# A hybrid decoder trunk on one core: GpSimd's scaling moved ahead of its gathers, two chunks' token sums moved to GpSimd, last query blocks in descending order

## The diff under test

Three things. Within a step, GpSimd issues the scaling of convolution tiles before the step's gather. The token sums of chunks 0 and 1 of `B` leave VectorE's steps 29 and 31 and are made by GpSimd after its 32 steps, behind waits for the convolution's reads; VectorE waits for both before it makes the rest of chunk 2. The last eight steps, two heads, take their query blocks as 3, 2, 1, 0 and no longer as 0, 1, 2, 3.

```diff
 def item(n):
     pair, r = divmod(n, 8)
-    return 2 * pair + r % 2, r // 2
+    return 2 * pair + r % 2, 3 - r // 2 if pair == 3 else r // 2
...
             gather(0)
-            for n in range(32):
-                if n % 4 >= 2 and n < 30:
-                    s = 2 * (n // 4) + n % 4
-                    pool.wait_ge(v_used, s - 1)
-                    gather(s)
-                for g, i in C_SCALED_AT.get(n, ()):
-                    tile = stg[:, (2 * g + i) % 4, :]
-                    pool.wait_ge(conv_added, C_ADDS.index((g, "c2" if i else "c11" if g == 5 else "c12")) + 1)
-                    pool.tensor_tensor(tile, tile, rstd[:], ALU.mult).then_inc(conv_scaled, 1)
-
             def token_sums(X, XS, c):
...
+            for n in range(32):
+                for g, i in C_SCALED_AT.get(n, ()):
+                    tile = stg[:, (2 * g + i) % 4, :]
+                    pool.wait_ge(conv_added, C_ADDS.index((g, "c2" if i else "c11" if g == 5 else "c12")) + 1)
+                    pool.tensor_tensor(tile, tile, rstd[:], ALU.mult).then_inc(conv_scaled, 1)
+                if n % 4 >= 2 and n < 30:
+                    s = 2 * (n // 4) + n % 4
+                    pool.wait_ge(v_used, s - 1)
+                    gather(s)
+            pool.wait_ge(conv_prod, conv_done_at(5, "P3"))
+            pool.wait_ge(conv_read, 4)
+            token_sums(B, XT_AB, 0)
+            pool.wait_ge(v_used, 15)
+            pool.wait_ge(conv_read, 8)
+            token_sums(B, XT_AB, 1)
...
-                elif n == 29:
-                    dve.wait_ge(conv_prod, conv_done_at(5, "P3"))
-                    token_sums(B, XT_AB, 0, xt_ready)
-                elif n == 31:
-                    dve.wait_ge(v_used, 15)
-                    token_sums(B, XT_AB, 1, xt_ready)
...
             dve.wait_ge(sy_ready, 1)
+            dve.wait_ge(xt_ready, 2)
             token_sums(B, XT_AB, 2, xt_ready, TP - TH, TH)
```

## The computation

```python
def _conv_mla_mixer(a, conv_prev, cos, sin, w_in, conv_w, ...):
    hc, gc, gb, cq, ckv, kpe = _split_last(a @ w_in, (CONV_W, CONV_W, CONV_W, Q_RANK, KV_RANK, ROPE_DIM))
    up = jnp.concatenate([conv_prev, gc * hc], axis=1)
    conv = conv_w[0] * up[:, 0:t]
    for k in range(1, CONV_K):
        conv = conv + conv_w[k] * up[:, k:k + t]
    y_conv = gb * conv
    ...
    o_lat = attend(q_lat, q_pe, ckv, kpe)       # causal for the prompt, paged cache for the samples
    y_att = jnp.einsum('bthr,rhv->bthv', o_lat, w_uv).reshape(b, t, N_HEADS * V_DIM)
    y = jnp.concatenate([y_conv, y_att], axis=-1) @ w_out
```

## Baseline

| | before |
|---|---|
| median of 3 runs | 1493.66 us (1492.53 to 1494.95) |
| profiled execution's span | 1490.6 us |
| TensorE busy | 1455.9 us (98%) |
| VectorE busy | 1046.2 us (70%) |
| GpSimd busy | 134.6 us (9%) |
| chain that ended last, by engine | PE 92%, DVE 5%, POOL 1%, issue 1% |

### One profiled run, no edit

One profiled execution on the slowest core, in us unless ns is written; L12 is line 12 of the kernel. 1 busy time (PEld: TensorE's weight loads), 2 busy tenths in 40 slices (PEclk: granted clock), 3 DMA queues, 4 the chain that ended last, 5 costly groups with the idle time before them and its releaser, 6 DMA issues.

```text
span 1490.6 us, 19048 instructions
## 1 busy us (share of the span) xinstructions
PE 1455.9 (98%) x6992; PEld 1165.8 (78%) x6992; DVE 1046.2 (70%) x2121; ACT 292.0 (20%) x628; POOL 134.6 (9%) x142
## 2 busy tenths in 40 slices
PE   8999998999999999999999999999999999999997
PEld 6756665688888888888887878788888888888885
DVE  3667677787776766766848777787766767767847
ACT  4143322121001011011224320121011011011234
POOL 1125535000000000000100002200000000000100
PEclk9999999899999999999999999999999999999998
DMA  7358776222222222222222221122222222222201
GB/s 274 107 169 262 241 220 230 96 85 85 86 85 73 73 82 85 85 86 100 85 89 86 70 72 57 60 85 85 85 85 86 85 78 71 79 84 100 85 29 60
DMA packets 41853, 154.25 MB, mean 103 GB/s; under 512 B 6881, under 2 KB 21634, under 8 KB 28962
## 3 DMA queue, kind: packets, MB, share of 16 engines
q1 hardware_dynamic: 36642, 136.27, 26.4%
q0 software_dynamic: 5120, 16.78, 3.6%
HBM read 150.01 MB, written 3.02 MB: 103 GB/s over the span
## 4 chain that ended last, share of the span: by engine, by line
PE 92%; DVE 5%; POOL 1%; issue 1%; ACT 0%; DMA 0%; DVEq 0%; SPq 0%
PE psum L692 71%; PE psum L662 7%; PE psum L855 4%; PE psum L939 2%; PE psum L1047 1%; PE psum L989 1%; PE psum L786 1%; POOL arena L570 1%; PE psum L1082 1%; PE psum L647 1%; PE psum L1056 0%; PE psum L1004 0%; PE psum L903 0%; POOL arena L606 0%; PE psum L1132 0%
## 5 line engine op out<-in xcount | busy, mean ns | idle before, releaser
L692 PE MATMUL psum<-arena 128*128 128x272 f32 x2016 | 482.2, 395 | 0.0
L692 PEld LDWEIGHTS psum<-arena 128*128 128x128 f32 x2016 | 384.8, 191 | 79.7 <-DVEq L1508 0.2
L1512 DVE TENSOR_TENSOR arena<-psum,arena 128x272 f32<-128x272 f32 x564 | 249.0, 441 | 242.7 <-PE psum L692 219.4
L692 PE MATMUL psum<-B,ring 128*128 128x272 f32 x736 | 185.5, 394 | 0.0
L692 PE MATMUL psum<-arena,ring 128*128 128x272 f32 x672 | 167.7, 392 | 0.0
L692 PEld LDWEIGHTS psum<-B,ring 128*128 128x128 f32 x736 | 139.2, 190 | 29.3 <-issue 1.3
L692 PE MATMUL psum<-A,ring 128*128 128x272 f32 x608 | 152.6, 393 | 1.6 <-DVE A L2058 1.5
L692 PEld LDWEIGHTS psum<-arena,ring 128*128 128x128 f32 x672 | 127.4, 190 | 26.0
L1189 ACT ACTIVATE arena<-psum 128x272 f32<-128x272 f32 x84 | 33.2, 396 | 542.6 <-PE psum L692 542.4
L692 PEld LDWEIGHTS psum<-A,ring 128*128 128x128 f32 x608 | 115.4, 190 | 26.1 <-DVE A L2058 1.9
L692 PE MATMUL psum<-B,arena 128*128 128x272 f32 x368 | 92.5, 392 | 0.0
(11 more groups left out here) (284 smaller groups left out, 1432.2 us busy)
## 6 DMA issues: line engine op xcount, KB each, us to landing
ring<-in_weights SPq DMA_DIRECT2D x98, 1024.0 KB, 4.8
arena<-in_keys SPq DMA_DIRECT2D x128, 144.0 KB, 2.7
h<-in_xT SPq DMA_DIRECT2D x8, 544.0 KB, 6.8
out_yT<-A SPq DMA_DIRECT2D x16, 136.0 KB, 1.9
arena<-in_attw SPq DMA_DIRECT2D x1, 1536.0 KB, 17.5
arena<-in_wuq SPq DMA_DIRECT2D x1, 1216.0 KB, 14.3
arena<-in_pemb SPq DMA_DIRECT2D x2, 544.0 KB, 5.8
ring<-in_weights SPq DMA_DIRECT2D x2, 512.0 KB, 5.5
```

The costliest lines, as they stand in the source:

```text
L692: end = pe.matmul(bank(g, n), lhs[:, c, :], x(c), start=c == 0, stop=c == 3)
L1512: ins = dve.tensor_tensor(out, bank(g, n), more, ALU.add)
```

## A guess before measuring

The prediction took TensorE as nearly always busy, losing time to VectorE, which stands behind GpSimd. Terms 2 + 4 + 3 - 2 = 7 us come off the end, giving 1486.5 us, between 1481 and 1492.

## Measured

New time over old: 1.0022, so close to no change.

| | before | after |
|---|---|---|
| median | 1492.89 us (1490.72 to 1495.28, 17 runs) | 1496.61 us (1491.74 to 1500.07, 17 runs) |
| ratio | | 1.0022, 95% interval 1.0015 to 1.003 |
| profiled execution's span | 1490.6 us | 1489.9 us |

The change made the kernel 0.22% slower. The profiled execution of the changed kernel was the quickest of its 17 (1491.74 us, mean granted clock 0.991; the others had 0.988 to 0.990). Its trace shows where the waits are, but less of the loss than the median: its span is 0.7 us shorter than that of the kernel before.

A forecast was written before the change was run, and what follows sets the result against it.

The forecast's parts named there:

- VectorE's waits for GpSimd's scaling: Multiplications that begin and end a convolution column: most of VectorE's 10.2 us of waits should go with scaling ahead of gathers.
- VectorE's first waits: VectorE's first two waits on GpSimd: only about 2 us gained at the end, since TensorE ran on through them.
- TensorE's last gap: TensorE's transposes waiting 5.7 us for VectorE's normalised probabilities: shrinks to 1 or 2 us, counted as 4 us gained.
- the slow clock: Behind TensorE's 5.7 us gap: part of some 5 us lost to it comes back, counted as 3 us gained.
- GpSimd's work holding VectorE up and for later gathers: GpSimd's work can hold VectorE up and last gathers start about 2 us later: 2 us taken off the gain.
- The rival of the prediction: Delayed last gathers keep gap and slow clock while eight GpSimd operations stall VectorE: about 1497 us; chances 0.11 same, 0.07 slower.

## Looking back

### Why the prediction was wrong

**The cause.** The change makes GpSimd's scaling run beside VectorE's weight sums, and TensorE waits for those. A weight sum of 512 columns took 1.87 us beside a scaling and 0.69 us without one. TensorE stood idle 0.68 and 2.30 us for them near 203 and 228 us, and 0.47 us near 178, where it had run on before. Two runs show it: with the gathers put ahead of the scaling again, the rest of the change kept, the time fell from 1.0022 to 0.999 of the kernel before; and with everything of the change kept but VectorE's weight sums moved ahead of the adds that release the scaling, it fell to 0.9968. The second run moves no work between engines. In the profiled executions the mixer, from its first score product to the norm behind it, took 196.1 us before, 197.5 us after the change, and 195.5 and 194.6 us in these two kernels.

**Where the prediction was right.** VectorE's waits for GpSimd's scaling, 6.0 and 4.2 us, did go. The prediction counted them at about 2 us only, since TensorE ran on through the first two of them. That came out: in the kernel before TensorE waited 1.8 us for copies (L1832) that VectorE reached late behind these waits,

```profile
PE psum L939 <- DVE arena L1832: 1.8, 2, 1.2
```

and after the change it does not (with the gathers ahead again it waits 1.6 us there). That TensorE was nearly always busy, and that a GpSimd multiplication can hold VectorE up, was seen too: the prediction quoted 1.35 us for 32 columns beside a scaling.

**The steps that failed.** The prediction's sum was 7 us of gain: 2 us for VectorE's first waits, 4 us for TensorE's last gap, 3 us for the slow clock behind it, less 2 us for GpSimd's work holding VectorE up and for later gathers. Measured was a loss, the medians 3.7 us apart. By size most of the miss is in the 4 and 3 us, of which hardly anything came (below); they failed without the collision too, for with the gathers ahead again the gain was some 1 us and not 7. What turned a small gain into a loss is the collision, which had its place in the 2 us taken off.

That term gives no account of which VectorE instructions the scaling would meet, nor of whether TensorE waits for what they make. A wait of 4.2 us for GpSimd contained 2.6 us of scaling, done while VectorE stood still and TensorE ran on. Taking away the wait does not take away the scaling; it moves it beside the next VectorE instructions. There it cost 1.2 us twice, in each of three columns, and the second time on the operand that TensorE needed next: 3.5 us of idle TensorE and, in the profiled execution, 1.3 us of slower products behind the longest gap. A wait of VectorE that cost TensorE 1.8 us was exchanged for a shorter delay of VectorE that cost TensorE 3.5 us.

The price stood in the trace of the kernel before, where a scaling and a weight sum met at 122.8 us, and again at 144.9 us, without a gap of TensorE:

```profile
122.83 1.34 POOL L606 TENSOR_TENSOR arena<-arena,rstd 128x544 f32<-128x544 f32 x1 [0.71 <-DVEq L1780]
122.84 1.88 DVE L1764 TENSOR_TENSOR arena<-ring 128x512 f32<-128x512 f32 x1
```

The Trainium skill, page "SBUF — State Buffer", section "SBUF: two separate sides", says that VectorE and GpSimd share one pair of ports as an exclusive lock, held for a whole instruction, also against a VectorE instruction with two SBUF inputs when GpSimd reads SBUF. The trace agrees: an add of 272 columns that began with a scaling of 1.34 us ended 0.3 us after it (1.63 us, alone 0.44), while a VectorE add on PSUM beside a GpSimd subtraction kept its 0.29 us.

**TensorE's last gap did not shrink.** The prediction forecast that TensorE's waits for VectorE's normalised probabilities would go from 5.7 us to 1 or 2, by taking 3.5 us of token sums and a wait off VectorE. They came to 5.4 us after the change. The sums, now on GpSimd, followed a scaling without a break, and one normalisation of 256 columns ended only after both: 2.33 us (0.35 us in the kernel before), in front of a gap of 4.10 us. But that is not the whole of it. In no kernel that was run did these waits fall below 4.9 us; with ascending order again, the gathers ahead again, and the weight sums first they were

```profile
PE psum L1062 <- DVE rbuf L2009: 4.9, 2, 2.8
...
PE psum L1062 <- DVE rbuf L2009: 6.5, 2, 3.8
...
PE psum L1062 <- DVE rbuf L2009: 5.7, 3, 2.3
```

and with the token sums back on VectorE 6.1 us, where the kernel took 1.0012 of before. From 250 to 270 us VectorE was busy 18.25 of 20 us after the change and 16.60 before, time in which its instructions were held up included: it stayed the engine that TensorE waits for there. Why the waits stay in every kernel was not isolated.

**The slow clock was not given back, and came twice.** The prediction counted on 3 us of time back from it, with the last gap gone. The gap stayed, and the clock fell behind it as before (granted clock 0.83 from 260 to 280 us, before 0.75), and in the profiled execution also behind the new gap of 2.30 us (0.91 from 220 to 240 us, before 1.00), where eight products took 3.42 instead of 2.10 us. The same gap was followed by a slow clock in some traces and not in others: with the ascending order again the products behind it took 2.10 us. All 17 runs but two of the changed kernel had a mean granted clock of 0.988 or 0.989; the six with the weight sums ahead had 0.990 to 0.991. By an estimate that is some 2 to 3 us of 1490 us, if a lower mean is taken as time lost; it is a weak one, since with ascending order again executions with 0.992 and 0.993 took up to 1494.14 us, while those with 0.990 took 1492.77 to 1496.60 us. Where the clock fell in the runs without a trace stays open.

**The rival of the prediction**, that late gathers would land after TensorE wants their rows and keep the last gap, was real but small. The last gathers began 7.6 us later and not 2, 2.4 of that for the scaling ahead of them and the rest because TensorE read the slot later, and TensorE waited 1.27 us for rows. With the gather ahead of the scaling again in step 26 alone that wait vanished, and the time was 1.0017 of before against 1.0022, within both intervals.

**What stays open.** The descending order has a share in the loss: with the ascending order again, scaling ahead and token sums on GpSimd, the time was 1.0003 of before. With the token sums on VectorE no share shows (1.0012 descending, 1.0008 ascending, intervals overlapping), and it was not run alone; how it acts was not isolated. The new gaps stand in both of these ascending kernels too, so they do not set the time by themselves. The swap of the weight sums was not tried on the kernel before. It also removes the two collisions that the kernel before has, so how much of its 0.9968 it would win alone is not known. Of the 8 us between 1.0022 and 0.9968 the traces show 2.9 us in the mixer; the gaps and the slow products that vanish there come to 3.5 + 1.4 us. From the norm behind the mixer to 985 us, where the kernels do the same work, the traces took 695.3 us before, 693.7 us after and 691.9 us with the weight sums first, beside a granted clock of 0.97, 0.98 and 0.99 from 780 to 960 us. Whether that is chance of one execution each or follows from the change is not known.

### What to carry to other kernels

Before taking away a wait of VectorE for GpSimd, ask which VectorE instructions will then run beside the GpSimd work, and whether TensorE reads what they make. Where engines get in each other's way, time spent waiting is not all waste: part of it is the other engine's work done undisturbed. Put what TensorE needs next ahead of the instruction that releases GpSimd; here that swap of two loops turned a loss of 0.22% into a gain of 0.32%, of which the traces place 2.9 us in the stage it touches. And look for the price of a collision where it already happens: the kernel before had weight sums of 1.88 us in its own trace.

### What the runs showed of the hardware

A VectorE instruction beside two GpSimd instructions that follow each other closely ended only after both: 2.33 us for a normalisation of 256 columns (0.35 us alone) beside a scaling of 1.35 us and a subtraction of 0.77 us, although its record begins at 263.18 us, 0.11 us ahead of the scaling's. With the gathers ahead again, a multiplication of 32 columns took 2.21 us beside such a pair, 1.35 us beside a scaling alone in the kernel before, and 0.24 us by itself.

The clock behind equal gaps differed: behind 2.30 us of idle TensorE, eight products took 3.42, 3.04 and 2.98 us in three kernels and 2.10 us in two.
